# Block two's mixer of the second 256 tokens, run as two tiles of 128

## The chip, the cores and the metric

The kernel runs on one core of a Trainium2 chip. The metric is the device time of one execution in microseconds; lower is better. Times of before are the median of three runs.

## The reference, cut to what matters

Everything is float32, for 512 tokens of width 1024. Block one is a state-space and short-convolution mixer followed by PEER: each token looks up 128 experts, and each expert is one row of `peer_u` and one of `peer_v`:

```python
u = expert_u[eidx]
v = expert_v[eidx]
act = jax.nn.gelu(jnp.einsum('td,thkd->thk', xb, u).astype(jnp.float32), approximate=False)
return jnp.einsum('thk,thkd->td', (g * act).astype(v.dtype), v)
```

A final norm ends block one. Block two, the part that is changed, is:

```python
h = rmsnorm_2(x, pre_norm_mix[l])
proj = h @ w_in[l]                      # two gates of 1024, qa 512, ka, va, cq, ckv, kr
out_a = swa_sink_alibi_attention(...)   # 8 heads, window of 128 tokens
out_b = mla_attention(...)              # 8 heads, all earlier tokens, from a latent
merged = sigmoid(g_a) * (out_a @ w_o_a) + sigmoid(g_b) * (out_b @ w_o_b)
x = x + rmsnorm_2(merged @ w_out[l], post_norm_mix[l])
h2 = rmsnorm_2(x, pre_norm_mlp[l])
y = jnp.square(jax.nn.relu(h2 @ w_up[l])) @ w_down[l]
x = x + rmsnorm_2(y, post_norm_mlp[l])
```

Up to the residual is called the mixer here, the last three lines are the channel mixer.

## The kernel before, in words

The 512 tokens are worked on in two halves of 256, each of two tiles of 128 tokens. All 128 partitions of a tile hold one token each.

**The gather.** `Experts` (L1001 on) fetches the expert rows. One *set* is one expert row for each of the 128 tokens of a tile: 128 x 1024 floats, 0.524 MB, fetched by one indirect DMA that GpSimd (POOL) issues (L1050) into a ring of 16 slots, `expert_rows`. There are 512 sets for each half: for its first tile 128 sets of `peer_u`, each used by VectorE (DVE) in a dot product (`_dot`, L1124), then 128 of `peer_v`, each added into the sum (`_add`, L1134), then the same for its second tile. A tile is complete after its 256 sets (`_sum_up`). Between dots and adds stands one GELU on ScalarE (ACT), which `activate` issues. The slots come free as DVE uses them, so the gather goes as fast as DVE uses sets and DMA brings them, at most 16 sets ahead.

**Stages and the plan.** The other work is cut into stages. A stage begins on every engine with a wait until all four other queues have left the stage before (`enter`, `leave`, L114 is this wait). `plan(n)` gives the next stage n sets; DVE takes them in small portions inside the stage (`bg.use(dve, 3)` in norms and head stages, 4 for each step of attention at L2095, 6 at each of eight places of the output projection at L2166) and what is left over after `leave` (`use_rest`). Work after `leave` does not hold the next stage's other engines, but DVE reaches its own part of the next stage only afterwards. The first half's 512 sets run beside block one of the second half. The second half's 512 sets run beside block two of the first half: `PLAN_TWO` gives them to final norm 10, norm 14, projection 86, latent heads 44, attention 108, output projection 64, norm and residual 12, channel mixer's norm 16, and the rest, 158, to the channel mixer.

**Block two** is `block_two(half, ...)`, L447 on: `norm_turn` (final norm), `norm_turn` (norm and transposes), `project_two`, `latent_heads`, `attend`, `merge_two`, `norm_add`, and then `norm_turn`, `mlp`, `norm_add` for the channel mixer. It runs for the first half with the gather beside it and then for the second half with nothing beside it. `project_two` streams `w_in` in slabs of 1024 x 512 floats (2 MB) through two buffers; SyncE (SP) loads the next slab into a buffer when TensorE (PE) has done with it. The last 672 columns (keys, values and latents) come in a separate load, `rest`, of 2.7 MB. Weights of the queries and gates are the stationary operand and the tokens move, 256 columns at a time; for the latents the tokens are stationary and 512 weight columns move. `merge_two` loads `w_o_a`, `w_o_b` and two slabs of `w_out`, 2 MB each. In the trace each float32 matmul of the source shows as two instructions.

Of the kernel before, what the change touches and what calls it, by code (L numbers as in the profile page):

```python
# [21 lines left out]
TT = 2  # L22
# [9 lines left out]
PLAN_TWO = (10, 14, 86, 44, 108, 64, 12, 16)  # L32
# [57 lines left out]
def _program(nc, t, out, top):  # L90
# [225 lines left out]
    def first_slabs(tag, slots, weights, column):  # L316
# [3 lines left out]
        return [(slots[i], w[:, :, column + i * SLAB:column + (i + 1) * SLAB], landed[i]) for i in range(2)]  # L320
# [38 lines left out]
    with first:  # L359
# [22 lines left out]
        def block_one(half, buffers, lend, bg, plans):  # L382
# [33 lines left out]
            with ExitStack() as ctx:  # L416
# [5 lines left out]
                first += first_slabs("q", slab, t["peer_w_q"][0], 0)  # L422
# [24 lines left out]
    def block_two(half, seen, now, plans):  # L447

        x = part_h[half]
        plans = iter(plans)  # L450

        def plan():
            if now:
                now.plan(next(plans))

        plan()
        norm_turn("final_", x, None, None, 0, row_gain_dram=t["ln_final"].rearrange("(a d) -> a d", a=1), keep=x,
                  turn=False, bg=now, ready=(bg.complete, TT * (half + 1)))
        end_stage()
        with ExitStack() as ctx:  # L460
            gates2 = sbuf(ctx, "gates2", [P, 2 * KD, TOK])
            outs = sbuf(ctx, "attention_out", [P, (WA + HB * VB) // P, TOK])
            outA, outB = outs[:, 0:WA // P, :], outs[:, WA // P:, :]
            kaT, latent, kbT, values = seen[half]
            with ExitStack() as heads:
                qaT = sbuf(heads, "qaT", [P, WA // P, TOK])
                with ExitStack() as part:
                    xT = sbuf(part, "xT", [P, KD, TOK])
                    slab = [sbuf(part, f"in2_slab{i}", [P, KD, SLAB]) for i in range(2)]
                    first = first_slabs("in2", [s[:] for s in slab], t["w_in_2"][0], 0)  # L470
                    plan()
                    norm_turn("mix2_", x, small.mix2_gain, xT, 0, bg=now, ahead=first)
                    end_stage()
                    plan()
                    project_two(frame, slab_loader, xT, slab, [f[2] for f in first], gates2, qaT, kaT, latent,
                                outs[:].rearrange("p a (k n) -> p (a k) n", n=P).rearrange(
                                    "p (k j) n -> p k j n", j=KVA), now)
                    end_stage()
                qbT = sbuf(heads, "qbT", [QB, HB, TOK])
                plan()  # L480
                latent_heads(frame, ident, eps, small, (small_in, 16 * SMALL_LOADS), latent, qbT, kbT, values, half, now)
                end_stage()
                plan()
                attend(frame, (ident, identb, hidden), small, qaT, qbT, seen, outA, outB, half, now)
                end_stage()
            mixed2 = sbuf(ctx, "mixed2", [P, TT, D])
            plan()
            merge_two(frame, outA, outB, gates2, mixed2, now)
# [3 lines left out]
            end_stage()  # L492
        with ExitStack() as ctx:
# [3 lines left out]
            first = first_slabs("mlp", [s[:] for s in slab], t["w_up_2"][0], 0)  # L497
# [1108 lines left out]
O2_END = O2_KA + KVA * DA + LATENT  # L1606


def project_two(frame, slab_loader, xT, slab, landed, gates, qaT, kaT, latent, twice, bg):
# [3 lines left out]
    REST = O2_END - O2_KA  # L1613
    with ExitStack() as ctx:
        rest = sbuf(ctx, "in2_rest", [P, KD, REST])
        twice_ready = sem("ka_twice_ready")
        bank = [psum(ctx, f"in2_product{i}", [P, 2, TOK]) for i in range(4)]
        narrow = psum(ctx, "kr_product", [P, TT, ROPE])
        rest_in, product, drained, narrow_done = (
            sem(x) for x in ("in2_rest_in", "in2_product_done", "in2_drained", "kr_done"))  # L1620
        GATES, QA, KA = 8, 10, 11
# [10 lines left out]
        @block.tensor  # L1632
        def _(pe):
            enter(pe)
            def tiles(b, lhs):

                for j in range(2):
                    for k in range(KD):
# [702 lines left out]
```

## Time and profile before

| | us |
|---|---|
| median of 3 runs | 3125.3 |
| lowest and highest | 3116.25 and 3131.64 |
| profiled execution | 3135.11 |
| its span | 3133.3 |

Over the span PE is busy 75%, DVE 57%, ACT 16% and POOL 41%; 807.71 MB move, 258 GB/s on average, of which the gather's queue moves 536.94 MB. The trace tells where stages begin: SyncE issues the first load of each stage right after the common wait. The second half of block two without its channel mixer lies from 2586.8 to 2889.8 us.

### The profile page before, as it was taken

Reading aid. Unit: us, or ns where it says so; the run is one execution under the profiler, and the core shown is the slowest. Engines: PE = TensorE matmul, PEld = TensorE weight load, DVE = VectorE, ACT = ScalarE, POOL = GpSimd, SP = SyncE. Lnnn points to the kernel's source line nnn. Section 1 sums busy time; section 2 is a strip of 40 time slices with the busy share of each in tenths; the row PEclk is TensorE's granted clock in tenths of the full one; section 3 lists DMA queues with packets and bytes.
Section 4 is the critical chain, followed back from the end, with each engine's and each line's share of the span. In section 5 each row is a group of like instructions: output and inputs, shape, how many; then the busy total and the mean of one; then the engine's idle time right before and its main releaser. Section 6 shows DMA issues by size and latency. Waiting matters only on the chain. (4 is left out here: it accounts for less than half of the span.)

```text
span 3133.3 us, 26698 instructions
## 1 busy us (share of the span) xinstructions
PE 2357.5 (75%) x9260; PEld 1690.3 (54%) x9260; DVE 1790.5 (57%) x3562; ACT 511.2 (16%) x1333; POOL 1279.9 (41%) x1058
## 2 busy tenths in 40 slices
PE   6987899854788868887895761335378938787998
PEld 5846788554654547774652641114167417565863
DVE  2317110288988981853688789986876680352000
ACT  3412200111312220001121111100111001231100
POOL 0000000005775783662567877886886540000000
PEclk9998999987998989998997875557689979878999
DMA  5320444318999998996989999889899984003443
GB/s 139 135 81 1 148 143 152 128 54 318 403 402 353 406 384 323 358 371 264 335 287 364 412 410 346 287 280 348 319 410 414 416 354 181 20 30 120 153 150 112
DMA packets 292405, 807.71 MB, mean 258 GB/s; under 512 B 35744, under 2 KB 52128, under 8 KB 292272
## 3 DMA queue, kind: packets, MB, share of 16 engines
q0 software_dynamic: 147456, 536.94, 44.8%
q1 hardware_dynamic: 144816, 269.08, 23.5%
q8 instruction: 74, 1.21, 0.1%
q14 instruction: 59, 0.48, 0.0%
HBM read 803.84 MB, written 2.10 MB: 257 GB/s over the span
## 5 line engine op out<-in xcount | busy, mean ns | idle before, releaser
L1050 POOL DMA_INDIRECT expert_rows<-in_peer_u,chosen x512 | 677.4, 1323 | 972.9 <-DVE chosen L1582 700.1
L1050 POOL DMA_INDIRECT expert_rows<-in_peer_v,chosen x512 | 599.2, 1170 | 305.1 <-issue 138.0
L1124 DVE SCALAR_TENSOR_TENSOR expert_rows<-expert_rows,u 128x1024 f32<-128x1024 f32 x512 | 607.8, 1223 | 89.1 <-DMA expert_rows<-in_peer_u,chosen 83.7
L577 PE MATMUL product<-uT,in_slab 128*128 128x272 f32 (+1 forms) x1024 | 241.6, 392 | 83.3 <-DMA in_slab<-in_w_in 83.3
L1134 DVE SCALAR_TENSOR_TENSOR h<-expert_rows,expert_coef,h 128x1024 f32<-128x1024 f32 x198 | 255.0, 1288 | 33.8 <-DMA expert_rows<-in_peer_v,chosen 31.0
L1134 DVE SCALAR_TENSOR_TENSOR u<-expert_rows,expert_coef,u 128x1024 f32<-128x1024 f32 x193 | 248.7, 1289 | 35.8 <-DMA expert_rows<-in_peer_v,chosen 31.1
L577 PEld LDWEIGHTS product<-uT,in_slab 128*128 128x128 f32 x1024 | 194.0, 194 | 116.0 <-issue 81.3
L2279 PE MATMUL mlp_up<-mlp_xT,mlp_slab 128*128 128x256 f32 x1024 | 229.0, 387 | 16.4 <-DMA mlp_slab<-in_w_up 15.6
L1084 PE MATMUL expert_sum<-expert_rows,expert_diag 128*128 128x512 f32 x468 | 214.3, 607 | 19.9 <-ACT expert_diag L1071 15.4
L2279 PEld LDWEIGHTS mlp_up<-mlp_xT,mlp_slab 128*128 128x128 f32 x1024 | 198.7, 195 | 46.7 <-DMA mlp_slab<-in_w_up 16.3
L2289 PE MATMUL mlp_down<-mlp_slab,upT 128*128 128x512 f32 x512 | 221.3, 593 | 3.1 <-DMA mlp_slab<-in_w_down 3.1
L1247 PE MATMUL mix_product<-uT,mix_slab 128*128 128x258 f32 (+1 forms) x768 | 172.6, 388 | 9.2 <-DMA mix_slab<-in_w_in 8.7
L1247 PEld LDWEIGHTS mix_product<-uT,mix_slab 128*128 128x128 f32 x768 | 148.7, 194 | 32.9 <-issue 6.7
L2289 PEld LDWEIGHTS mlp_down<-mlp_slab,upT 128*128 128x128 f32 x512 | 96.8, 190 | 126.5 <-issue 118.9
L1639 PE MATMUL in_product<-xT,in_slab 128*128 128x256 f32 x640 | 145.6, 392 | 23.0 <-DMA in_slab<-in_w_in 22.2
L1084 PEld LDWEIGHTS expert_sum<-expert_rows,expert_diag 128*128 128x128 f32 x468 | 86.8, 192 | 123.7 <-issue 110.1
L1639 PEld LDWEIGHTS in_product<-xT,in_slab 128*128 128x128 f32 x640 | 125.9, 197 | 42.7 <-DMA in_slab<-in_w_in 21.3
L2227 DVE RECIPROCAL post_mlp_scale<-post_mlp_root 128x1 f32<-128x1 f32 x4 | 0.6, 158 | 227.1 <-DMA post_mlp_gain<-in_post_norm_mlp 227.1
L1976 PE MATMUL att_turned<-ident,probs 128*128 128x128 f32 x136 | 36.9, 367 | 123.2 <-ACT probsT L2024 115.0
L1237 PE MATMUL y_turned<-uT,mix_slab 128*128 128x256 f32 x512 | 116.0, 391 | 16.9 <-issue 12.8
L1247 PE MATMUL mix_product<-yT,mix_slab 128*128 128x256 f32 x512 | 114.8, 387 | 16.6 <-DMA mix_slab<-in_ssd_w_out 16.6
L602 PE MATMUL product<-in_slab,uT 128*128 128x512 f32 x256 | 115.1, 611 | 8.0 <-DMA in_slab<-in_w_in 5.6
(375 smaller groups left out, 3042.0 us busy)
## 6 DMA issues: line engine op xcount, KB each, us to landing
in_slab<-in_w_in SPq DMA_DIRECT2D x34, 2048.0 KB, 13.2
mix_slab<-in_w_in SPq DMA_DIRECT2D x20, 2048.0 KB, 10.2
mlp_slab<-in_w_up SPq DMA_DIRECT2D x16, 2048.0 KB, 15.3
mlp_slab<-in_w_down SPq DMA_DIRECT2D x16, 2048.0 KB, 10.9
mix_slab<-in_ssd_w_out SPq DMA_DIRECT2D x8, 2048.0 KB, 13.3
mix_slab<-in_sc_w_out SPq DMA_DIRECT2D x4, 2048.0 KB, 8.7
mix_slab<-in_w_o SPq DMA_DIRECT2D x4, 2048.0 KB, 11.8
expert_rows<-in_peer_w_q SPq DMA_DIRECT2D x4, 2048.0 KB, 11.2
```

The costliest lines, as they stand in the source:

```text
L577: ins = pe.matmul(bank[n % 4][:, 0:W], slab[s][:, k, c:c + P], uT[:, k, A:A + W], start=k == 0, stop=k == KD - 1)
L602: ins = pe.matmul(bank[n % 4][:], uT[:, k, at:at + P], slab[s % 2][:, k, :], start=k == 0, stop=k == KD - 1)
L1050: pool.indirect_dma_start(out=self.row(n), out_offset=None, in_=self.tables[0 if dot else 1], in_offset=bass.IndirectOffsetOnAxis(ap=picks ...
L1084: ins = pe.matmul(self.total[side][:], self.diag[:, k % self.DIAGS, :], self.row(unit)[:, side * 512:(side + 1) * 512], start=k == self.by ...
L1124: dve.scalar_tensor_tensor(self.row(n), self.row(n), 1.0, u, ALU.mult, ALU.mult, accum_out=dot).then_inc(self.rows_used, 1)
L1134: dve.scalar_tensor_tensor(o, self.row(n), coef, o, ALU.mult, ALU.add).then_inc(self.rows_used, 1)
L1237: ins = pe.matmul(turned[2 * s + q][:, j, :], slab[s][:, k, c:c + P], uT[:, k, own], start=k == 0, stop=k == KD - 1)
L1247: ins = pe.matmul(pair[r % 2][:, j, 0:w], lhs(j, k), rhs(k), start=k == 0, stop=k == k_tiles - 1)
L1639: ins = pe.matmul(bank[b][:, j, :], lhs(j, k), xT[:, k, :], start=k == 0, stop=k == KD - 1)
L1976: ins = pe.transpose(t_bank[u % 2][:, i * P:(i + 1) * P], p_[u % 4][:, i * P:(i + 1) * P], ident[:])
L2279: ins = pe.matmul(bank[n][:, j, :], up_slab[n // 2][:, k, c:c + P], xT[:, k, :], start=k == 0, stop=k == KD - 1)
L2289: ins = pe.matmul(down[2 * m + side][:], upT[:, k, m * P:(m + 1) * P], down_slab[s % 2][:, k % PER, side * 512:(side + 1) * 512], start=k ...
```

## The change

The first half keeps its form. For the second half the mixer is called once for each of its two tiles (`mix_two(first, T, ...)`, T tiles from tile `first`): tile 2 runs after the first half's channel mixer with the last gathered sets beside it, tile 3 after the gather. The second half's channel mixer then runs for both tiles together. So the second half's mixer weights are loaded twice, and the 512 sets are planned over three more parts: `PLAN_TWO` now gives 10, 14, 80, 30, 110, 50, 8 to the first half's mixer, 14 and 108 to its channel mixer, and 4, 6, 26, 10, 24, 12 and the last 6 to the stages of tile 2's mixer. `project_two` also has another order for all its calls: first everything that uses `rest`, then the slab of queries, then the four slabs of gates. In `mlp` the GELU is issued at pair 14 of 16, no longer at pair 8.

```diff
-PLAN_TWO = (10, 14, 86, 44, 108, 64, 12, 16)
+PLAN_TWO = (10, 14, 80, 30, 110, 50, 8, 14, 108, 4, 6, 26, 10, 24, 12)
...
-    def block_two(half, seen, now, plans):
+    def mix_two(first, T, seen, now, plan):
+
+        half, off = divmod(first, TT)
+        W = T * P
+        x = part_h[half][:, off:off + T, :]
         plan()
         norm_turn("final_", x, None, None, 0, row_gain_dram=t["ln_final"].rearrange("(a d) -> a d", a=1), keep=x,
-                  turn=False, bg=now, ready=(bg.complete, TT * (half + 1)))
+                  turn=False, bg=now, ready=(bg.complete, first + T))
...
     with ExitStack() as ctx:
+        plans = iter(PLAN_TWO + (2 * UNITS,))
+        plan = lambda: bg.plan(next(plans))
         seen = [keys_and_values(ctx)]
         with experts:
-            block_two(0, seen, bg, PLAN_TWO + (2 * UNITS,))
-        seen.append(keys_and_values(ctx))
-        block_two(1, seen, None, ())
+            mix_two(0, TT, seen, bg, plan)
+            mlp_two(0, bg, plan)
+            seen.append(keys_and_values(ctx))
+            mix_two(TT, 1, seen, bg, plan)
+        mix_two(TT + 1, 1, seen, None, lambda: None)
+        mlp_two(1, None, lambda: None)
...
             sp.dma_start(rest[:], w_in[:, :, O2_KA:O2_END]).then_inc(rest_in, 16)
-            slab_loader(sp, [s[:] for s in slab], landed, product, 2,
-                        [(lambda s: w_in[:, :, ds(s * SLAB, SLAB)], 4)])
-            sp.wait_ge(product, 6)
-            sp.dma_start(slab[0][:], w_in[:, :, O2_QA:O2_QA + SLAB]).then_inc(landed[0], 16)
+            for i in range(2, 5):
+                sp.wait_ge(product, GATES + 2 * (i - 2))
+                sp.dma_start(slab[i % 2][:], w_in[:, :, IN2_COLUMNS[i]:IN2_COLUMNS[i] + SLAB]).then_inc(landed[i % 2], 16)
...
             pe.wait_ge(rest_in, 16)
-            pe.wait_ge(twice_ready, KVA)
-            pe.wait_ge(drained, QA + 1)
-            tiles(QA % 4, lambda j, k: twice[:, k, j, :])
-            for m in range(TT):
-                n = KA + m
-                pe.wait_ge(drained, n + 1)
-                for k in range(KD):
-                    ins = pe.matmul(bank[n % 4][:].rearrange("p a b -> p (a b)"), xT[:, k, m * P:(m + 1) * P],
-                                    rest[:, k, KVA * DA:KVA * DA + 512], start=k == 0, stop=k == KD - 1)
-                ins.then_inc(product, 1)
-            for m in range(TT):
+            for m in range(T):
                 for k in range(KD):
                     ins = pe.matmul(narrow[:, m, :], xT[:, k, m * P:(m + 1) * P], rest[:, k, KVA * DA + 512:],
                                     start=k == 0, stop=k == KD - 1)
             ins.then_inc(narrow_done, 1)
+            pe.wait_ge(twice_ready, KVA)
+            tiles(0, lambda j, k: twice[:, k, j, :])
+            for m in range(T):
+                for k in range(KD):
+                    ins = pe.matmul(bank[LAT + m][:], xT[:, k, m * P:(m + 1) * P],
+                                    rest[:, k, KVA * DA:KVA * DA + 512], start=k == 0, stop=k == KD - 1)
+                ins.then_inc(product, 1)
+            for i in range(5):
+                pe.wait_ge(landed[i % 2], 16 * (i // 2 + 1))
+                for q in range(2):
+                    tiles(QA + 2 * i + q, lambda j, k: slab[i % 2][:, k, (2 * q + j) * P:(2 * q + j + 1) * P])
...
-                if bg and n == PAIRS // 2:
+                if bg and n == PAIRS - 2:
                     bg.activate(act)
```

**The rows of the order.** On VectorE, from the end of the first half's channel mixer into the second half. Before, the last adds and the sum of the last tile stand ahead of the channel mixer's residual, and the second half's final norm follows without sets:

```order
L1134 SCALAR_TENSOR_TENSOR h<-expert_rows,expert_coef,h 128x1024
L1134 SCALAR_TENSOR_TENSOR u<-expert_rows,expert_coef,u 128x1024
L1140 TENSOR_TENSOR h<-h,u 128x1024
L2220 UNCONDITIONAL_BRANCH
L2227 RECIPROCAL post_mlp_scale<-post_mlp_root 128x1
L2230 SCALAR_TENSOR_TENSOR post_mlp_term_627<-mlp_y,post_mlp_scale,post_mlp_gain 128x1024
```

Now, in the final norm and the norm of tile 2 that follow that residual:

```order
L266 RECIPROCAL final_scale<-final_root 128x1
L1140 SCALAR_TENSOR_TENSOR h<-expert_rows,expert_coef,h 128x1024
L1140 SCALAR_TENSOR_TENSOR u<-expert_rows,expert_coef,u 128x1024
L1140 SCALAR_TENSOR_TENSOR h<-expert_rows,expert_coef,h 128x1024
L271 SCALAR_TENSOR_TENSOR h<-h,final_scale,final_row_gain 128x1024
L1140 SCALAR_TENSOR_TENSOR u<-expert_rows,expert_coef,u 128x1024
L260 UNCONDITIONAL_BRANCH
L266 RECIPROCAL mix_scale<-mix_root 128x1
```

The adds of sets (L1134 before, L1140 now) have moved from in front of the residual into the stages of tile 2's mixer.

On TensorE, the projection of the second half. Before, 256 columns move and the slabs come first:

```order
L1639 MATMUL in_product_694<-xT,in_slab_667 128x256 x16
L1639 MATMUL in_product_695<-xT,in_slab_667 128x256 x16
L1639 MATMUL in_product_696<-xT,in_slab_668 128x256 x16
L1639 MATMUL in_product_697<-xT,in_slab_668 128x256 x16
L1639 MATMUL in_product_694<-xT,in_slab_667 128x256 x16
```

Now, for tile 2 (and once more, with other buffer numbers, for tile 3):

```order
L1659 MATMUL kr_product<-in_rest,xT 128x32 x8
L1653 MATMUL in_product_692<-xT,gates_662 128x128 x16
L1666 MATMUL in_product_693<-in_rest,xT 128x512 x8
L1653 MATMUL in_product_694<-xT,in_slab_666 128x128 x16
L1653 MATMUL in_product_695<-xT,in_slab_666 128x128 x16
L1653 MATMUL in_product_692<-xT,in_slab_667 128x128 x16
```

Each load of weights into the array now serves 128 moving columns, and the products of `rest` stand first.

## Rows read from the trace of the kernel before

**Rows 1.** The page, the span in 40 slices: DMA's busy share.
```profile
DMA  5320444318999998996989999889899984003443
```

**Rows 2.** The page, groups of instructions: one add of a set on VectorE.
```profile
L1134 DVE SCALAR_TENSOR_TENSOR h<-expert_rows,expert_coef,h 128x1024 f32<-128x1024 f32 x198 | 255.0, 1288 | 33.8 <-DMA expert_rows<-in_peer_v,chosen 31.0
```

**Rows 3.** Timeline of SyncE: start, duration, the load issued. Where stages begin.
```profile
1708.77 0.99 SPq L231 DMA_DIRECT2D in_slab<-in_w_in  x2
1726.20 0.37 SPq L1625 DMA_DIRECT2D in_rest<-in_w_in  x1
...
2538.92 0.34 SPq L2196 DMA_DIRECT2D post_mlp_gain<-in_post_norm_mlp  x1
...
2586.80 0.34 SPq L224 DMA_DIRECT2D final_row_gain<-in_ln_final  x1
2593.07 1.02 SPq L231 DMA_DIRECT2D in_slab<-in_w_in  x2
2601.02 0.37 SPq L1625 DMA_DIRECT2D in_rest<-in_w_in  x1
...
2694.93 0.37 SPq L1751 DMA_DIRECT2D w_q_b<-in_w_q_b  x1
...
2719.38 0.34 SPq L1938 DMA_DIRECT2D pos_row_i<-in_positions  x1
2812.44 0.38 SPq L2114 DMA_DIRECT2D out_slab<-in_w_o_a  x1
...
2880.97 0.34 SPq L2196 DMA_DIRECT2D post_mix_gain<-in_post_norm_mix  x1
2889.83 0.99 SPq L231 DMA_DIRECT2D mlp_slab<-in_w_up  x2
...
3120.94 0.34 SPq L2196 DMA_DIRECT2D post_mlp_gain<-in_post_norm_mlp  x1
```

**Rows 4.** Stretches: start:end length, busy time by engine, granted clock, DMA share, GB/s.
```profile
1726.00:1849.00 123.00, 100.42 (x416) 81.04 (x416) 95.65 (x157) 11.80 (x20) 99.83 (x77) 0.89 1.03 411
1945.00:2126.00 181.00, 58.64 (x167) 30.67 (x167) 166.84 (x275) 20.23 (x79) 150.51 (x101) 0.50 0.84 296
...
2140.00:2248.00 108.00, 60.26 (x192) 38.68 (x192) 80.00 (x135) 2.39 (x4) 73.10 (x50) 0.78 0.90 323
2290.00:2423.00 133.00, 117.81 (x512) 101.07 (x511) 90.86 (x113) 20.52 (x33) 100.19 (x84) 0.95 1.03 413
2423.00:2537.00 114.00, 111.22 (x256) 48.14 (x256) 79.58 (x63) 0.93 (x3) 66.55 (x62) 1.00 1.03 416
2537.00:2577.00 40.00, 0.00 (x0) 0.00 (x0) 37.80 (x30) 5.94 (x11) 17.29 (x16) 0.53 0.91 363
...
2812.00:2881.00 69.00, 58.28 (x193) 38.20 (x192) 8.56 (x13) 2.39 (x4) 0.00 (x0) 0.93 0.33 122
```

**Rows 5.** Timeline of VectorE: start, duration, operation, idle time before it.
```profile
2370.12 0.29 DVE L1111 TENSOR_TENSOR expert_coef<-expert_coef,weight 128x128 f32<-128x128 f32 x1 [15.41 <-ACT expert_coef L1098]
...
2577.23 1.23 DVE L1140 TENSOR_TENSOR h<-h,u 128x1024 f32<-128x1024 f32 x1
```

**Rows 6.** Timeline of TensorE, the end of the second half's projection.
```profile
2677.23 13.90 PE L1663 MATMUL in_product<-in_rest,xT 128*128 128x512 f32 x32
2690.96 3.65 PE L1668 MATMUL kr_product<-in_rest,xT 128*128 128x32 f32 x32
```

**Rows 7.** DMA, 2586 to 2890 us: queue total; loads with KB each, us to landing.
```profile
q1 hardware_dynamic: 10225, 24.25, 21.5%
...
in_slab<-in_w_in SPq DMA_DIRECT2D x5, 2048.0 KB, 7.6
...
in_rest<-in_w_in SPq DMA_DIRECT2D x1, 2688.0 KB, 12.6
```

**Rows 8.** DMA, 1693 to 1900 us, with the gather beside it.
```profile
in_rest<-in_w_in SPq DMA_DIRECT2D x1, 2688.0 KB, 31.3
```

**Rows 9.** Timeline of ScalarE: the first exponential of the second half's attention.
```profile
2728.08 0.51 ACT L2016 ACTIVATE probs<-biased,att_bias 128x257 f32<-128x257 f32 x1
```

More of the change, by code:

```diff
@@ L465, in block_two @@
+            latent, values = latent[:, off:off + T, :], values[:, off:off + T, :, :]
             with ExitStack() as heads:
-                qaT = sbuf(heads, "qaT", [P, WA // P, TOK])
+                qaT = sbuf(heads, "qaT", [P, WA // P, W])
                 with ExitStack() as part:
-                    xT = sbuf(part, "xT", [P, KD, TOK])
+                    xT = sbuf(part, "xT", [P, KD, W])
                     slab = [sbuf(part, f"in2_slab{i}", [P, KD, SLAB]) for i in range(2)]
-                    first = first_slabs("in2", [s[:] for s in slab], t["w_in_2"][0], 0)
+                    first_two = first_slabs("in2", [s[:] for s in slab], t["w_in_2"][0], IN2_COLUMNS)
@@ L492, in block_two, with mlp_two @@
             end_stage()
+    def mlp_two(half, now, plan):
+        x = part_h[half]
         with ExitStack() as ctx:
@@ L496, in block_two @@
             slab = [sbuf(ctx, f"mlp_slab{i}", [P, KD, SLAB]) for i in range(2)]
-            first = first_slabs("mlp", [s[:] for s in slab], t["w_up_2"][0], 0)
+            first = first_slabs("mlp", [s[:] for s in slab], t["w_up_2"][0])
             plan()
@@ L1606, with project_two @@
 O2_END = O2_KA + KVA * DA + LATENT
-def project_two(frame, slab_loader, xT, slab, landed, gates, qaT, kaT, latent, twice, bg):
+IN2_COLUMNS = (O2_QA, 0, SLAB, 2 * SLAB, 3 * SLAB)
+def project_two(frame, xT, slab, landed, gates, qaT, kaT, latent, T, bg):
     nc, t, sem, sbuf, psum, block, enter, leave, leave_sync = frame
@@ L1687, in _ @@
-            n = GATES
-            for dst in [qaT[:, 0:2, :], qaT[:, 2:4, :], kaT[:]]:
+            act.wait_ge(rest_in, 16)
+            for j in range(KVA):
+                act.activation(twice[:, :, j, :].rearrange("p k (a d) -> p k a d", a=2),
+                               rest[:, :, j * DA:(j + 1) * DA].unsqueeze(2).to_broadcast([P, KD, 2, DA]),
+                               ACT.Copy).then_inc(twice_ready, 1)
+            act.wait_ge(narrow_done, 1)
+            act.activation(latent[:, :, 512:], narrow, ACT.Copy)
@@ L1689, in _ @@
+            act.wait_ge(product, 1)
+            act.activation(kaT, both[0], ACT.Copy).then_inc(drained, 1)
+            for m in range(T):
+                act.wait_ge(product, LAT + m + 1)
+                act.activation(latent[:, m, 0:512], bank[LAT + m][:], ACT.Copy).then_inc(drained, 1)
+            for q in range(2):
+                n = QA + q
                 act.wait_ge(product, n + 1)
-                act.activation(dst, bank[n % 4][:], ACT.Copy).then_inc(drained, 1)
-                n += 1
@@ L1758, in _ @@
             n = 0
-            for m in range(TT):
+            for m in range(T):
                 for j, (a, w) in enumerate(((CQ, Q_LORA), (CKV, KV_LORA))):
@@ L1871, in _ @@
             pe.wait_ge(w_in, 32)
-            for m in range(TT):
+            for m in range(T):
                 for side in range(2):
@@ L1950, in scores @@
                 side = slice(h % 2 * DA, h % 2 * DA + DA)
-                for part in range(half + 1):
+                for part in range(len(seen)):
                     own = [k for k in ks if k // TT == part]
@@ L2043, in _ @@
             chain.wait()
-            for m in range(TT):
+            for m in range(T):
                 for k in range(2):
-                    at = max(half * TT + m - 1 + k, 0)
+                    at = max(first + m - 1 + k, 0)
                     chain.mark(dve.tensor_scalar(neg[:, m, k, :], row[:, at * P:(at + 1) * P], pos[:, m:m + 1], None,
@@ L2224, in _ @@
             dve.wait_ge(gain_in, 16)
-            for m in range(TT):
+            for m in range(T):
                 dve.wait_ge(rooted, m + 1)
```

192 lines of the change are left out of this document (85 added, 107 removed).

## The prediction

> **What bounds the kernel now.** I read the page's slices first, then SyncE's timeline for the stage borders, then stretches by stage. The DMA slices [rows 1] divide the kernel: from the tenth slice to the thirty-third the DMA engines are mostly 8 or 9 tenths busy, afterwards 0 to 4. That busy stretch is the gather. It ends at 2577.2 with the last tile's sum [rows 5], and 2586.8 is where the second half of block two starts [rows 3]. From there nothing runs beside it, 546.5 us to the end: mixer 303.0 (2586.8 to 2889.8), channel mixer 243.5.
>
> Inside the gather the limit changes from stage to stage [rows 4]. In the first half's projection DMA is full (411 GB/s, share 1.03). In attention it is VectorE, busy 166.8 of 181 us, while DMA falls to 296 GB/s. In the output projection, 2140 to 2248, neither is full: it is TensorE's own chain with VectorE in it. The channel mixer's matmuls end near 2537, but its sets last until 2577: 40 us in which TensorE does nothing.
>
> **The sum, on the profiled execution** (3135.1, which lies 9.8 above the median of 3125.3; I add the difference to the median).
>
> **1. The first half's mixer: -28.** Its plan, with the channel mixer's norm, falls from 354 sets to 316. At 1.29 us a set [rows 2] that is 49 us at most, and 0 at least. By stage: 6 sets fewer in the projection, where DMA is full, at 0.524 MB / 411 GB/s = 1.28 us: -7.7. 14 fewer in the latent heads, where the vector engine works alone: -18. Two more in attention: +2.6. 14 fewer in the output projection: nothing, because 48 sets still sit at its eight places and only those after `leave` go. Six fewer in the two norms: about -5.5. The new order of the projection puts TensorE behind `rest`, which landed 31.3 us after its issue [rows 8]. After that come 38 us of products, 14 us for the slab already there and three slabs at 15 each (6.95 MB had taken the 48.7 us from 1708.8 to that landing, so 2.1 MB take 15): 128 us instead of the 123 of the stretch. The cover is the transfer time: 80 sets and 13.2 MB of weights are 55.1 MB, 134 us at 411 GB/s. So this delay costs nothing while that cover stays, and 5 us without it.
>
> **2. The channel mixer's overhang: -36.** With 108 sets instead of 158 and 33.6 MB of weights the transfers need 90.2 MB / 413 GB/s = 218 us, less than the 247 us from 2290 to 2537. The GELU came 80 us into the stage before [rows 5], at pair 8 of 16; six pairs of 133 / 16 = 8.3 us later it comes some 130 us in. VectorE waited 15.4 us for it before; now it has 68 dots to do before it needs it, so the wait should be short, and the 40 adds behind it fit into the 114 us of the down projection. What is queued behind the GELU on ScalarE is the ReLU of the last two pairs; those are wanted only at the end of the down projection. So the post-norm stage starts at 2538.9 - 28 and takes 12.4, as the same stage does at the end of the kernel (3120.9 to 3133.3) [rows 3]. Tile 2 starts at 2523.3 instead of 2586.8: **-63.5** for both terms.
>
> **3. One tile's mixer alone.** From the second half's borders [rows 3], what 128 tokens need:
> - Projection, from the issue of the slabs: 101.9 before. `rest` lands 12.6 after its issue, 20.5 after the slabs' [rows 3, 7]. A matmul instruction of 32 moving columns takes 3.65 / 32 = 0.114 us, one of 512 takes 0.434 [rows 6]. The change's 128 columns aren't in these rows; the bounds are 0.114 and half of what 256 cost, and both agree (the 512 instructions of 256 columns in the first stretch of the channel mixer are busy 117.8 us [rows 4], half of 0.230 is 0.115). I take 0.114. Then 16 x 0.114, 32 x 0.114, 16 x 0.434 and 64 x 0.114 give 19.7, and 40.2 is reached. A slab is used in 7.3 and lands in 7.6 [rows 7], and SyncE reloads a buffer only after its last product, so the four slabs of gates take 30: **71**.
> - Latent heads 24.5 to 15.5; attention 93.1 to 53 (8.7 until the first exponential [rows 9] and the drain don't halve, and tile 3's heads see four blocks). Output projection 68.5 to 38.5: 58.3 of matmul [rows 4] halves, about 10 us for the first weights stay. Norms 15.2 to 11.
> Together 303 becomes **189: -114** in the tail.
>
> **4. Tile 2's mixer beside the gather: +259.5**, all of it new on the path. The bare chain is 186 (its latent heads see three blocks). To it come 88 sets:
> - Projection: with the gather beside it `rest` landed 48.7 after the slabs' issue (17.4 + 31.3) [rows 3, 8], against 20.5 without. Only 36 sets are asked for in these stages, so I take +20 between the bounds 0 and 28. Its 26 sets hide in TensorE's chain.
> - Final norm, latent heads: 3 and 9 sets that the stage's chain runs through: +4.5, +10.
> - Attention: 24 sets in six steps of four. Before, 27 such steps took 181 us [rows 4], 6.7 each; without sets the second half's 84 us after the first exponential are 35 steps of 2.4. 6 x 4.3, about +25.
> - Output projection: 12 sets in its first two places and their transfers beside the weights: +5 (0 to 15). The last six sets and the sum, 6 x 1.29 + 1.2, stand ahead of tile 3's final norm: +9.
> The extra weights are 24.25 MB [rows 7], 59 us at 411 GB/s; they flow while DMA would be idle and are not added again. POOL's queue keeps its 1024 gathers in their order.
>
> **Sum:** -63.5 + 259.5 - 114 = **+82**. On the median 3125.3 that is **3207**. The break-even is a tile 2 block of 63.5 + 114 = 178 us, and the bare chain alone is 186.
>
> **A rule of the skill that weighs on this.** In the second half's projection all TensorE's work ran in one piece. In the first half's, with waits for slabs, the granted clock was 0.89, in its output projection 0.78 against 0.93 in the second half's [rows 4]. My terms take durations at the upper level (2.4 GHz). The Trainium skill, "TensorE: Matmul & The Clock Gate", section "HAM oscillation", says that with 128 rows of tokens each block of matmuls becomes shorter than the wait for its weights, and the array falls to its lower clock every time; by that rule the time would come out as in the second rival. The trace agrees only in part: waits lowered the mean clock, they didn't halve it.
>
> **The rivals.**
> *Well covered (0.14).* No contention for `rest` and half of the vector engine's sets hide in other waits. The block is 211, the total +33: 3158. For it: the ring holds 16 sets ahead. Against: attention had VectorE 92% busy with sets.
> *The clock falls (0.06).* One tile's projection has 49 us of matmul by the prices above, its output projection 28.5. At the lower level (1.2 GHz) both double: +155 for two tiles, less about 25 that fills slab waits, +130: 3337. For it: 7.3 us of products between slabs that need 7.6. Against: the gaps are short in the tail, and a wait of some 10 us in the second half's output projection left 0.93.
> *No change (0.07).* Term 1 is worth its full 49 and tile 2 costs its bare 186: -84.5 + 186 - 114 = -12.5: 3113. It asks for every bound at once.
> *Faster: the transfers alone set the gather's end (0.08).* From 1693 the 512 sets, one channel mixer and now two mixers are 268.4 + 33.6 + 48.5 = 350.5 MB, at 411 GB/s 853 us: the gather and tile 2's mixer would be done at 2546. Then 189 + 243.5 follow: 2979 on the trace, 2971 on the median. It decides if tile 2's stages fit under the transfers of their 88 sets, which are 113 us. For it: DMA's share was 1.03 in three of the six gather stretches shown [rows 4]. Against: a bare chain of 186.
>
> **How the numbers follow.** The forecast has 0.65, its own range 3165 to 3250: terms 3 and 4 by their bounds (-33, +25) and 10 more for the clock. The range 3130 to 3255 takes in the covered case and the nearer part of no change; the transfers' case, the clock's and the rest of no change stay out, under 0.2. About 0.5%, 15.6 us, is what a measurement of this kernel can tell from no change. Slower 0.65 + 0.14 + 0.06 = 0.85, same 0.07, faster 0.08.
>
> **What the changed profile would show.** The first half's channel mixer's matmuls end near 2509 instead of 2537, tile 2's final norm starts near 2523, its last sum stands near 2780, tile 3's mixer is about 189 long, and the last 243.5 are unchanged. In tile 2's projection TensorE idles some 30 us or more before its first product, released by `rest`; in tile 2's attention VectorE is near full in the first six steps and DMA is mostly idle afterwards. A block for tile 2 under 178 us makes the prediction wrong in sign, one near 210 in size. Matmuls of 128 columns above 0.15 us, or a clock near 0.5 in tile 3's projection, would speak for the clock.

## The result and the profile after

| | before | after |
|---|---|---|
| median, us | 3125.3 | 3243.8 (4 runs) |
| lowest and highest | 3116.25 and 3131.64 | 3240.85 and 3256.09 |
| profiled execution, its span | 3135.1, 3133.3 | 3245.8, 3244.0 |
| megabytes moved | 807.71 | 832.04 |

The change makes the kernel slower: the ratio is 1.0375, with a 95% interval of 1.0349 to 1.0400. That is +118 us where +82 was forecast.

SyncE's timeline of the changed kernel shows the stage borders, as [rows 3] do for the kernel before (start, duration, the load issued):

```profile
1694.24 0.34 SPq L224 DMA_DIRECT2D final_row_gain<-in_ln_final  x1
...
2258.83 0.99 SPq L231 DMA_DIRECT2D mlp_slab<-in_w_up  x2
...
2521.51 0.34 SPq L2199 DMA_DIRECT2D post_mlp_gain<-in_post_norm_mlp  x1
...
2533.67 0.34 SPq L224 DMA_DIRECT2D final_row_gain<-in_ln_final  x1
2540.29 1.02 SPq L231 DMA_DIRECT2D in_slab<-in_w_in  x2
2549.34 4.89 SPq L1637 DMA_DIRECT2D in_rest<-in_w_in  x1
...
2801.88 0.34 SPq L224 DMA_DIRECT2D final_row_gain<-in_ln_final  x1
...
2998.24 1.00 SPq L231 DMA_DIRECT2D mlp_slab<-in_w_up  x2
```

Four differences give the whole. Tile 2 starts at 2533.7 instead of 2586.8: -53.1. Its mixer takes 268.2. Tile 3's takes 196.4 (2801.88 to 2998.24) in place of the 303.0 for both: -106.7. The tail is 245.8 instead of 243.5: +2.3. Together that is +110.7, the difference of the two spans. The other 8 us of the medians' difference come from the profiled execution before, which was 9.8 above its median; that of after is only 2.0 above.

The page's DMA slices, to be held against [rows 1]: in the 32nd to the 34th, under tile 2's mixer, they fall to 7, 5 and 6 tenths, so the last part of the gather no longer keeps the DMA engines full.

```profile
DMA  4320444429999997977899978898998756323443
```

TensorE's timeline in tile 2's projection (start, duration, operation, count, idle time before it and its releaser):

```profile
2588.05 3.59 PE L1659 MATMUL kr_product<-in_rest,xT 128*128 128x32 f32 x16 [39.27 <-DMA in_rest<-in_w_in]
2591.45 5.47 PE L1653 MATMUL in_product<-xT,gates 128*128 128x128 f32 x32
2596.76 7.03 PE L1666 MATMUL in_product<-in_rest,xT 128*128 128x512 f32 x16
2603.63 14.45 PE L1653 MATMUL in_product<-xT,in_slab 128*128 128x128 f32 x128
2618.60 14.56 PE L1653 MATMUL in_product<-xT,in_slab 128*128 128x128 f32 x128 [0.52 <-DMA in_slab<-in_w_in]
2634.31 7.41 PE L1653 MATMUL in_product<-xT,in_slab 128*128 128x128 f32 x64 [1.15 <-DMA in_slab<-in_w_in]
```

TensorE idles 39.3 us for `rest`, which landed 47.8 us after the slabs were issued. After that the products run with waits of 0.5 and 1.2 us only, at 14.45 / 128 = 0.113 us for 128 columns.

The stages of tile 2, then tile 3's mixer, as stretches (columns as in [rows 4]): mixer of tile 2, mixer of tile 3, and of tile 2 the projection, attention and output projection.

```profile
2533.67:2801.88 268.21, 136.25 (x775) 107.32 (x775) 154.63 (x255) 42.68 (x109) 82.22 (x72) 0.71 0.63 232
2801.88:2998.24 196.36, 138.85 (x783) 105.73 (x783) 49.98 (x170) 43.54 (x105) 0.00 (x0) 0.80 0.34 124
2540.29:2642.20 101.91, 54.22 (x392) 49.08 (x392) 41.77 (x35) 11.93 (x27) 35.16 (x34) 0.73 0.81 314
2668.15:2737.89 69.74, 37.23 (x192) 26.82 (x192) 57.26 (x128) 16.91 (x49) 30.63 (x25) 0.64 0.56 193
2737.89:2786.55 48.66, 33.49 (x160) 25.13 (x160) 18.97 (x24) 1.19 (x2) 2.67 (x2) 0.82 0.52 195
```

The two mixers have nearly the same TensorE work (136 and 139 us busy). They differ by 72 us, and what is added in tile 2 is the gather: 232 GB/s instead of 124, VectorE busy 155 us instead of 50.

### The profile page after: what moved, and what is told of

The parts are those of the page before. It is cut to its first block and busy times, and to the rows that moved or that the text cites. A ratio compares the mean times of both kernels' runs of the same rounds, so it can differ in the third digit from the quotient of the medians.

```text
span 3244.0 us, 27869 instructions
## 1 busy us (share of the span) xinstructions
PE 2391.9 (74%) x9740; PEld 1729.6 (53%) x9740; DVE 1791.3 (55%) x3613; ACT 526.5 (16%) x1374; POOL 1294.9 (40%) x1058
## 2 busy tenths in 40 slices
DMA packets 302635, 832.04 MB, mean 256 GB/s; under 512 B 35984, under 2 KB 52368, under 8 KB 302496
## 3 DMA queue, kind: packets, MB, share of 16 engines
q0 software_dynamic: 147456, 536.94, 43.7%
q8 instruction: 78, 1.28, 0.2%
## 5 line engine op out<-in xcount | busy, mean ns | idle before, releaser
L1056 POOL DMA_INDIRECT expert_rows<-in_peer_v,chosen x512 | 612.3, 1196 | 456.3 <-DVE h L1140 226.0
L1140 DVE SCALAR_TENSOR_TENSOR h<-expert_rows,expert_coef,h 128x1024 f32<-128x1024 f32 x198 | 254.4, 1285 | 21.5 <-DMA expert_rows<-in_peer_v,chosen 18.3
L1140 DVE SCALAR_TENSOR_TENSOR u<-expert_rows,expert_coef,u 128x1024 f32<-128x1024 f32 x193 | 248.4, 1287 | 29.7 <-DMA expert_rows<-in_peer_v,chosen 24.2
L1090 PE MATMUL expert_sum<-expert_rows,expert_diag 128*128 128x512 f32 x468 | 213.8, 606 | 19.9 <-ACT expert_diag L1077 15.4
L1653 PE MATMUL in_product<-xT,in_slab 128*128 128x128 f32 (+1 forms) x960 | 146.6, 315 | 15.1 <-DMA in_slab<-in_w_in 15.1
L1653 PEld LDWEIGHTS in_product<-xT,in_slab 128*128 128x128 f32 x960 | 135.6, 194 | 27.3 <-DMA in_slab<-in_w_in 16.6
```

The source lines that it names most:

```text
L1056: pool.indirect_dma_start(out=self.row(n), out_offset=None, in_=self.tables[0 if dot else 1], in_offset=bass.IndirectOffsetOnAxis(ap=picks ...
L1090: ins = pe.matmul(self.total[side][:], self.diag[:, k % self.DIAGS, :], self.row(unit)[:, side * 512:(side + 1) * 512], start=k == self.by ...
L1140: dve.scalar_tensor_tensor(o, self.row(n), coef, o, ALU.mult, ALU.add).then_inc(self.rows_used, 1)
L1653: ins = pe.matmul(both[n % 4][:, j, :], lhs(j, k), xT[:, k, :], start=k == 0, stop=k == KD - 1)
```

## The experiments

The slowdown has three possible causes: the split itself, the new order of the projection that came with it, and tile 2's place beside the gather. The next kernels take them apart.

**Split, both tiles after the gather.** The plan and the GELU's place are those of before; the new order stays.

```diff
-PLAN_TWO = (10, 14, 80, 30, 110, 50, 8, 14, 108, 4, 6, 26, 10, 24, 12)
+PLAN_TWO = (10, 14, 86, 44, 108, 64, 12, 16)
...
-            mix_two(TT, 1, seen, bg, plan)
+        mix_two(TT, 1, seen, None, lambda: None)
         mix_two(TT + 1, 1, seen, None, lambda: None)
...
-                if bg and n == PAIRS - 2:
+                if bg and n == PAIRS // 2:
```

> The second half's mixer tile by tile, but both tiles after the gather, with the sets planned as before the change (and the GELU at pair 8 again); the projection keeps its new order. Theory (each price by its own part: new order about 18 us in the first half, the split itself the rest): the first half is 18 later, then two one-tile mixers of about 190 and 196 us stand for the 303 of before: 3125 + 18 + 83 = 3226, so running tile 2 beside the gather gained nothing against this. Rival A (the split is cheap, the cost of the change is the gather's contention with tile 2): about 3150. Rival B (the new order is the main cost): about 3170, and x2 as slow.

Measured: 3214.1 us, ratio to before 1.0259 (1.0237 to 1.0281): nearest to the theory's 3226, and 12 less. SyncE's borders in this kernel: tile 2's final norm, tile 3's, the channel mixer.

```profile
2581.99 0.34 SPq L224 DMA_DIRECT2D final_row_gain<-in_ln_final  x1
...
2774.71 0.34 SPq L224 DMA_DIRECT2D final_row_gain<-in_ln_final  x1
...
2972.34 0.99 SPq L231 DMA_DIRECT2D mlp_slab<-in_w_up  x2
```

Two mixers of one tile take 192.7 and 197.6 us, together 390.3, where one of two tiles took 303.0. Most of the slowdown is there without any overlap. Putting tile 2 beside the gather, with the plan and the GELU's place that belong to it, then cost another 30 us.

**New order only.** The second half's mixer is whole and stands after the gather.

```diff
-            mix_two(TT, 1, seen, bg, plan)
-        mix_two(TT + 1, 1, seen, None, lambda: None)
+        mix_two(TT, TT, seen, None, lambda: None)
```

(with the plan and the GELU's place of before, as above)

> The mixer of the second half whole again and the sets planned as before; of the change only the new order of the projection is left, in both halves. Theory: in the first half TensorE waits some 31 us for the last columns and ends the projection 25 us later, of which VectorE's sets cover a part: +18; in the second half the first product waits some 12 us for those columns: +12. 3125 + 30 = 3155. Rival A (contention): 3125 to 3135, since the order is covered. Rival B (order is the main cost): over 3180.

Measured: 3148.0 us, ratio 1.0065 (1.0043 to 1.0088), 20 us above the 3128.1 of before, measured beside it. The theory had 30. Its borders:

```profile
1691.96 0.34 SPq L224 DMA_DIRECT2D final_row_gain<-in_ln_final  x1
...
2266.93 0.99 SPq L231 DMA_DIRECT2D mlp_slab<-in_w_up  x2
...
2576.66 0.34 SPq L224 DMA_DIRECT2D final_row_gain<-in_ln_final  x1
...
2897.09 0.99 SPq L231 DMA_DIRECT2D mlp_slab<-in_w_up  x2
```

The first half's mixer takes 575.0 us, to the tenth what it took before (1693.25 to 2268.28): with the plan of before the order is free there, where the theory had +18. In the second half the mixer takes 320.4 instead of 303.0: +17.4, with no gather to hide the wait.

**The old order in the first half alone**, the rest as changed. `rest` is still loaded as before; in the first half everything that uses it comes last again.

```diff
+SLABS_FIRST = lambda T: T == TT
...
-    LAT, QA, GATES = 1, 1 + T, 3 + T
+    late = SLABS_FIRST(T)
+    LAT, QA, GATES = (11, 0, 2) if late else (1, 1 + T, 3 + T)
+    KA = 10 if late else 0
...
+            if not late:
+                of_rest()
             for i in range(5):
                 pe.wait_ge(landed[i % 2], 16 * (i // 2 + 1))
                 for q in range(2):
                     tiles(QA + 2 * i + q, lambda j, k: slab[i % 2][:, k, (2 * q + j) * P:(2 * q + j + 1) * P])
+            if late:
+                of_rest()
```

> The changed kernel, but the first half's projection in the order of before (slabs first, the last columns last); tiles 2 and 3 keep the new order. Theory: the first half's projection is 25 us shorter and the end comes 15 to 18 us earlier: 3244 - 16 = 3228. Rival A (the delay of the first projection was covered by the sets): 3240 to 3244. Rival B: under 3200.

Measured: 3232.3 us, ratio 1.0336 (1.0313 to 1.0360), 11.5 less than the change: between the theory's 3228 and rival A's 3240. Its borders:

```profile
1691.53 0.34 SPq L224 DMA_DIRECT2D final_row_gain<-in_ln_final  x1
...
1846.76 0.37 SPq L1781 DMA_DIRECT2D w_q_b<-in_w_q_b  x1
...
1889.87 0.34 SPq L1968 DMA_DIRECT2D pos_row_i<-in_positions  x1
2111.82 0.38 SPq L2146 DMA_DIRECT2D out_slab<-in_w_o_a  x1
...
2234.63 0.99 SPq L231 DMA_DIRECT2D mlp_slab<-in_w_up  x2
```

Here the first half's mixer takes 543.1 us: 31.9 less than before, while the changed kernel's takes 564.6 (1694.24 to 2258.83), only 10.4 less. In the changed kernel TensorE's row for the first product of that projection, and those of the slabs behind it:

```profile
1757.35 7.01 PE L1659 MATMUL kr_product<-in_rest,xT 128*128 128x32 f32 x32 [32.04 <-DMA in_rest<-in_w_in]
1764.17 9.49 PE L1653 MATMUL in_product<-xT,gates 128*128 128x256 f32 x32
1773.49 13.90 PE L1666 MATMUL in_product<-in_rest,xT 128*128 128x512 f32 x32
1787.22 27.79 PE L1653 MATMUL in_product<-xT,in_slab 128*128 128x256 f32 x128
1820.55 29.34 PE L1653 MATMUL in_product<-xT,in_slab 128*128 128x256 f32 x128 [5.53 <-DMA in_slab<-in_w_in]
1855.91 16.61 PE L1653 MATMUL in_product<-xT,in_slab 128*128 128x256 f32 x64 [6.02 <-DMA in_slab<-in_w_in]
```

It ends at 1872.5. While TensorE waits, neither slab buffer comes free: the third slab is issued at 1801.2, when the first has been used, where before it was on its way from 1742.8.

**The plan of before in the first half, new order kept.** This fills the fourth corner.

```diff
-PLAN_TWO = (10, 14, 80, 30, 110, 50, 8, 14, 108, 4, 6, 26, 10, 24, 12)
+PLAN_TWO = (10, 14, 86, 44, 108, 64, 12, 16, 70, 4, 6, 26, 10, 24, 12)
```

> The changed kernel (3243.8 us) with the first half's mixer on the plan of before (10, 14, 86, 44, 108, 64, 12, 16), and the 38 sets that stand there again taken out of the channel mixer (70 instead of 108); 88 beside tile 2 as in the change. Theory A (the new order's delay and the 38 sets lie beside each other in the first half, so that either is paid for by the other): the first half's mixer takes 575 us instead of 564.6, the channel mixer with 38 sets fewer loses 5 to 10 of its 262.7, and the total stays at 3240 to 3248. Theory B (my prediction's: the 38 sets were worth 28 us there whatever the order): the total goes up by 20 or more, 3262 to 3272.

Measured: 3253.4 us, ratio 1.0420 (1.0395 to 1.0445), so 9.6 above the change: nearer to theory A, but outside its range.

```profile
1695.47 0.34 SPq L224 DMA_DIRECT2D final_row_gain<-in_ln_final  x1
...
2266.42 0.99 SPq L231 DMA_DIRECT2D mlp_slab<-in_w_up  x2
...
2526.56 0.34 SPq L2199 DMA_DIRECT2D post_mlp_gain<-in_post_norm_mlp  x1
```

The first half's mixer takes 570.9 and the channel mixer 260.1 (262.7 in the change). The other experiments' traces repeat each of the four corners, so the first half's mixer can be read with its scatter:

| first half's mixer, us | old order | new order |
|---|---|---|
| plan of before | 575.0, 569.0 | 575.0, 569.4, 570.9 |
| fewer sets | 543.1, 548.7 | 564.6, 563.6 |

Fewer sets are worth 20 to 32 us with the old order and 5 to 11 with the new one. The order costs nothing with the plan of before and 15 to 21 with the new one; the medians give 11.5 for it (3243.8 against 3232.3). Each eats part of the other, and the borders say where (each row from one pair of traces):

| the new order adds, us | norms and projection | latent heads | attention | rest of the mixer |
|---|---|---|---|---|
| with the plan of before | +23.6 | -16.7 | -3.9 | -3.2 |
| with fewer sets | +23.7 | -9.0 | +4.2 | +2.6 |

The projection gets 24 us longer either way. VectorE uses sets during that time, and finds fewer of them left in the latent heads. Its dot products in the stretch of the latent heads, in this order: before, new order only; then with fewer sets the old order in the first half, and the change:

```profile
L1124 DVE SCALAR_TENSOR_TENSOR expert_rows<-expert_rows,u 128x1024 f32<-128x1024 f32 x23 | 27.8, 1228 | 3.7 <-DMA expert_rows<-in_peer_u,chosen 3.2
```

```profile
L1129 DVE SCALAR_TENSOR_TENSOR expert_rows<-expert_rows,u 128x1024 f32<-128x1024 f32 x9 | 10.5, 1221 | 0.0
```

```profile
L1130 DVE SCALAR_TENSOR_TENSOR expert_rows<-expert_rows,u 128x1024 f32<-128x1024 f32 x17 | 20.5, 1231 | 3.4 <-DMA expert_rows<-in_peer_u,chosen 3.2
```

```profile
L1130 DVE SCALAR_TENSOR_TENSOR expert_rows<-expert_rows,u 128x1024 f32<-128x1024 f32 x9 | 10.5, 1220 | 0.0
```

With the plan of before 14 sets leave the latent heads, with fewer sets 8; in either case 9 are left. That accounts for the -16.7 and the -9.0, at some 1.2 us a set. The differences behind them, in attention and the rest, are partly scatter and are not explained by a run.

**Split with the old order everywhere**, both tiles after the gather and the plan of before:

```diff
-SLABS_FIRST = lambda T: T == TT
+SLABS_FIRST = lambda T: True
```

> The split with both tiles after the gather and the plan of before (3214 us with the new order), but in the projections of both tiles, and of the first half, the slabs' products come first and those of the rest last, as before. If the new order's wait for the rest is part of what the split costs (TensorE waited 14.5 us for it in tile 3): 10 to 14 us less per tile, 3186 to 3194. If the wait only moves to the later slabs, since the rest's 2.5 MB stand ahead of slab 3 in either order: 3205 to 3214. The split would then cost 60 to 90 us against 3125 of before in either case, more than all that the order can give.

Measured: 3185.2 us, ratio 1.0196 (1.0174 to 1.0218), 29 less than the split with the new order: the first theory, a little beyond its range. Borders of tile 2, tile 3 and the channel mixer, and TensorE's first slabs:

```profile
2578.76 0.34 SPq L224 DMA_DIRECT2D final_row_gain<-in_ln_final  x1
...
2758.57 0.34 SPq L224 DMA_DIRECT2D final_row_gain<-in_ln_final  x1
...
2941.59 0.99 SPq L231 DMA_DIRECT2D mlp_slab<-in_w_up  x2
```

```profile
2591.29 17.40 PE L1661 MATMUL in_product<-xT,in_slab 128*128 128x128 f32 x128 [2.78 <-DMA in_slab<-in_w_in]
2610.47 14.56 PE L1661 MATMUL in_product<-xT,in_slab 128*128 128x128 f32 x128 [1.78 <-DMA in_slab<-in_w_in]
```

The waits shrink to 2.8 and 1.8 us. The two mixers take 179.8 and 183.0, still 59.8 more than the 303.0 of the whole one. By the borders of both tiles against those of before, 23.0 of that lie in the projection, 7.8 in the latent heads, 8.1 in attention, 12.5 in the output projection and 8.3 in the norms: no stage halves.

**`rest` ahead of the slabs**, one stage earlier for tiles 2 and 3 (the first half keeps the old order, as in the run with the old order there alone):

```diff
+                    early = T == 1 and (sbuf(part, "in2_rest", [P, KD, O2_END - O2_KA]), sem("in2_rest_in", keep=True))
+                    loads = list(first_two)
+                    if early:
+                        loads.insert(0, (early[0][:], t["w_in_2"][0].rearrange("(k p) n -> p k n", p=P)[:, :, O2_KA:O2_END],
+                                         early[1]))
...
-                    norm_turn("mix2_", x, small.mix2_gain, xT, 0, bg=now, ahead=first_two)
+                    norm_turn("mix2_", x, small.mix2_gain, xT, 0, bg=now, ahead=loads,
```

> As x3, and for tiles 2 and 3 the load of the last 672 columns is issued one stage earlier, ahead of the two slabs. Theory: TensorE's wait before its first product of tile 2 (39 us) falls to about 10, tile 2 gains 28 and tile 3, where nothing contends, 11: x3 - 39, about 3189. Rival A (contention for DMA as such, whatever the order of the loads): the slabs come as much later as these columns come earlier, x3 - 10 at most. Rival C (TensorE's clock, cooled by the wait): more than 45 less than x3.

Measured: 3216.6 us, ratio 1.0270 (1.0238 to 1.0303). That is 15.7 under the kernel it builds on, where the theory had 39 and rival A 10 at most. By the borders tile 3's mixer gained 10.3 (187.1 for 197.4), nearly the 11 of the theory, and tile 2's only 10.2 (263.9 for 274.0) instead of 28. TensorE in tile 2:

```profile
2549.51 3.60 PE L1678 MATMUL kr_product<-in_rest,xT 128*128 128x32 f32 x16 [11.29 <-DMA in_rest<-in_w_in]
...
2576.65 9.04 PE L1670 MATMUL in_product<-xT,in_slab 128*128 128x128 f32 x64 [4.01 <-DMA in_slab<-in_w_in]
2592.69 9.86 PE L1670 MATMUL in_product<-xT,in_slab 128*128 128x128 f32 x64 [7.00 <-DMA in_slab<-in_w_in]
2605.59 17.36 PE L1670 MATMUL in_product<-xT,in_slab 128*128 128x128 f32 x128 [3.04 <-DMA in_slab<-in_w_in]
```

The wait for `rest` falls from 40.1 to 11.3, but 14.1 come back as waits for slabs, and the products between them take 9.0 to 9.9 for a slab instead of 7.3: the granted clock in the slabs' stretch is 0.85, against 1.00 in the changed kernel, where they ran in one piece. So beside the gather the transfers are the limit of that stage, whichever of them TensorE waits for.

**24 sets of tile 2's attention moved to its projection:**

```diff
-PLAN_TWO = (10, 14, 80, 30, 110, 50, 8, 14, 108, 4, 6, 26, 10, 24, 12)
+PLAN_TWO = (10, 14, 80, 30, 110, 50, 8, 14, 108, 4, 6, 50, 10, 0, 12)
```

> The changed kernel, but of the 88 sets beside tile 2 the 24 of attention's tail are used in the projection (50 there instead of 26, none after attention's own). Changed kernel: 3243.8 us. Theory A (in the projection TensorE waits for transfers, and the gather's rows share them): the 24 sets bring 24 x 0.52 MB = 12.6 MB more beside the slabs, the projection grows by 15 to 25 us, attention shrinks by 19 to 25 (24 x 1.04 us), total 3238 to 3250. Theory B (VectorE stands idle there and the transfers have room): the projection keeps its 102 us and attention loses 19: 3225.

Measured: 3246.5 us (3226.5 to 3258.9 in six runs), ratio 1.0402 (1.0371 to 1.0432), theory A. Projection and attention of tile 2 as stretches:

```profile
2534.69:2656.93 122.24, 58.19 (x392) 53.05 (x392) 72.46 (x59) 11.91 (x27) 61.29 (x58) 0.71 0.92 364
2682.97:2732.04 49.07, 39.29 (x192) 28.37 (x192) 28.86 (x104) 16.78 (x49) 0.93 (x1) 0.67 0.05 17
```

Against the changed kernel the projection grew by 20.3 us and attention shrank by 20.7: 0.85 us a set in either. In the projection TensorE's waits for slabs grew from 1.7 to 17.1 us, while its wait for `rest` stayed (40.2 for 39.3), so there the price is that of transfers. In attention VectorE was busy 28.9 us instead of 57.3. Of the places for these sets only this one was tried.

**The other way: TensorE takes part of the adds**, in the kernel before, without any split. In the first half's attention VectorE was busy 220 of 241 us (the expectation says 235), so 25 of 100 adds (2 of 8), then 37 (3 of 8), go through the diagonal products that this kernel already uses elsewhere. The expectations say 26 and 38; the edit gives 25 and 37, and so many diagonals stand in the traces.

```diff
+    IN_ATTENTION = (1, 5)
...
+        self.tensor_units += [n for n in range(UNITS + 156, UNITS + 2 * SLOTS) if n % 8 in self.IN_ATTENTION]
...
+        if bg:
+            bg.share_with_tensor(ctx, psum)
...
+                if bg:
+                    bg.tensor_sums(pe, 4 * (u + 1))
...
+                if bg:
+                    bg.diagonals(act, 4 * (u + 1))
```

(`IN_ATTENTION = (1, 3, 5)` in the second)

> The kernel before, but TensorE sums 26 of the 100 additions that fall into the first half's attention (2 of 8), through diagonal matrices as it does elsewhere in this kernel. Kernel before: 3125 us. Theory A (VectorE is the bound of that stage: it is busy 235 of its 241 us): 26 x 1.29 = 33 us less, of which the last diagonal's waits take some: 3095 to 3105. Theory B (GpSimd's issue of the gathers is the bound as well: 143 issues of 1.42 + 0.26 us fill the same 241 us): at most 10 us less, 3115 to 3125.

> As the run with 2 of 8, with 3 of 8 (38 additions to TensorE). Theory A: 38 x 1.29 = 49 us of VectorE less, transfers (143 sets of 0.52 MB at 411 GB/s are 183 us) do not stop it before 183: 3080 to 3090. Theory B: no better than 2 of 8, 3110 to 3125.

Measured: 3118.1 us, ratio 0.9984 (0.9970 to 0.9997), and 3115.7 us, ratio 0.9977 (0.9964 to 0.9989), against 3124.3 of before, measured beside them. Theory B for both in size, though 3 of 8 is a little better. Attention itself took 240.8 us before, then 230.3 and 228.8. The gather's issues on GpSimd from 1900 to 2100 us (count, busy, mean ns, idle before and its releaser), before and with 3 of 8:

```profile
L1050 POOL DMA_INDIRECT expert_rows<-in_peer_v,chosen x116 | 165.9, 1430 | 43.2 <-issue 35.1 <-DVE expert_rows L1124 8.2
```

```profile
L1052 POOL DMA_INDIRECT expert_rows<-in_peer_v,chosen x120 | 153.8, 1282 | 36.6 <-issue 36.3 <-PE expert_sum L1086 0.3
L1052 POOL DMA_INDIRECT expert_rows<-in_peer_u,chosen x8 | 9.2, 1144 | 2.4 <-issue 2.4
```

GpSimd hardly ever waits for a free row in either: 8.2 of 200 us before, 0.3 with 3 of 8. With 3 of 8 it is TensorE that waits for rows:

```profile
PE expert_sum L1086 <- DMA expert_rows<-in_peer_v,chosen: 76.1, 14, 40.6
```

Of these 76.1 us, 40.6 are one wait, ahead of the first such row. VectorE in turn waits 42 us for TensorE's scores. DMA's share is 0.91 there, with 331 GB/s, so the transfers are not full. All this fits GpSimd's own pace as the limit, 128 issues in 200 us after and 116 before; no run changed that pace by itself. GpSimd's issues became shorter (1.43 to 1.28 us) while VectorE was busy 155 of the 200 us instead of 188; that the one causes the other wasn't tested either. The version with 3 of 8 is the fastest of all here, by 0.2% over the kernel before.

## Why the prediction was right in sign and short in size

The medians of four kernels add up to the change. The split in the old order: 3185.2 - 3124.3 = +61. The new order everywhere: 3214.1 - 3185.2 = +29. Tile 2 beside the gather with the new plan: 3243.8 - 3214.1 = +30. The kernel before, measured beside each of them, had medians from 3124.3 to 3128.1, so each step is good to some 4 us. The forecast's terms give 186 + 189 - 303 = +72 for the first two steps together and 259.5 - 186 - 63.5 = +10 for the third.

The forecast was 36.5 too low. Against it stand +17.6 in term 1, -8.2 in term 2, +7.4 in term 3, +8.7 in term 4, +2.3 in the tail and +1 ahead of the change; the last 7.8 are the profiled execution before, whose distance from its median was carried over to the changed kernel. The slower direction came from the forecast's own reason, a tile 2 block above the break-even of 178 us. That term 2 hides half of term 1's miss is luck.

**Term 1, the first half's mixer: forecast -28, measured -10.4.** This is the step that failed. The saving itself was about right: with the old order the same plan gave -31.9 against before, and 20 at least over the traces of the table above. It came in other stages than forecast: nothing in the projection (-7.7 forecast), and -26.1 in latent heads and attention together (-15.4 forecast). In the latent heads of before DMA's share was 0.98, so VectorE did not work alone there, as the forecast had it. What failed is the sentence "this delay costs nothing while that cover stays". The delay was forecast as 5 us (128 for 123) and is 24: from 1725.9 the new projection took 146.6. The products of `rest` took 30 us for the 24 assumed, since the first 64 ran slower after the idle time (granted clock 0.65 from 1757 to 1774), and the last three slabs took 57.5 for 45, because they landed 19 to 20 us after their release and not 15. That is 13 us more than the cover of 134 us of transfers. With the plan of before the cover would be 142 by the same sum, also less than 147, and yet the order cost nothing there; so the cover of one stage was the wrong measure. The delay is won back by sets in the stages behind it: 14 dots in the latent heads with the plan of before, 8 with the new one, which had taken sets out there. The forecast counted those sets only as a gain.

**Term 2, the channel mixer's overhang: forecast -36, measured -43.7.** The borders give it: 2258.8 to 2533.7 is 274.8 where 318.5 stood before. The GELU came later, as the change has it, and VectorE waited 7.5 us for it instead of 15.4. TensorE's last product of the down projection ended at 2519, 260 us after the stage's first load; forecast were 2509 and the 269 of before. Tile 2 started 53.1 earlier; 63.5 were forecast.

**Term 3, one tile alone: forecast 189, measured 196.4** (192.7 for tile 2 without gather). Projection 73.9 for 71, latent heads 16.9 for 15.5, attention 54.3 for 53, output projection 39.8 for 38.5, norms 11.5 for 11. The miss of 7 is spread over all stages.

**Term 4, tile 2's block: forecast 259.5, measured 268.2.** By stage, forecast and measured: projection 91 and 101.9; latent heads 25.5 and 26.0; attention 75 and 69.7; output projection 43.5 and 48.7; final norm, last norm, last sets and sum 24.5 and 21.9. The projection is the most mis-sized part, by 10.9; the output projection is 5.2 above and attention 5.3 below. I took +20 of bounds 0 and 28, arguing that only 36 sets are asked for. But the plan doesn't spread them over the stages: GpSimd issued 34 sets' rows in the 47.8 us until `rest` had landed, and the DMA engines moved 401 GB/s. From 2603 to 2642, while TensorE worked, neither GpSimd nor VectorE did anything, and DMA's share was 0.49. So `rest` landed at 47.8 us, almost the upper bound (48.7). Moving `rest` forward, or 24 sets backward, confirmed that transfers and not their order are the limit there.

**The rivals.** *The clock falls* did not come: 128 columns took 0.113 us, as priced at the upper level, and the granted clock was 1.00 from 2603 to 2642. The Trainium skill ("TensorE: Matmul & The Clock Gate", "HAM oscillation") lets the array drop where each block of matmuls is shorter than the wait for the next weights. Here the blocks were longer: 14.5 us of products stood between waits of 0.5 and 1.2 us, so these rows don't contradict it; behind the one long wait, of 39.3 us, the granted clock was 0.77 from 2588 to 2603. With `rest` moved forward, blocks of 9.0 to 9.9 us stood behind waits of 4 to 7 us, still longer than the waits; there the clock's mean fell to 0.85. *Well covered*, *no change* and *faster* all asked for a tile 2 block of 211 or less. Its 268 left them no room.

The overlap itself can be summed from the borders, counted from the start of the first half's mixer. The 88 sets beside tile 2 cost 268.2 - 192.7 = 75.5 us there. Taking them out ahead of it let tile 2 start 44.6 us earlier than in the split without overlap (839.4 us after that start for 884.1). With the old order in the first half it was 64.8 earlier (819.3), against 81.3 that the sets then cost in tile 2 (274.0). So the overlap loses in both, by 31 and 17 us, as the medians say (+30, and 3232.3 - 3214.1 = +18).

## What to carry over

Splitting a stage whose weights have to be fetched again is priced first without any overlap, as one run: here it cost 61 us, more than the 40 us that TensorE stood idle at the gather's end. A delay may be won back by background work that waits behind it; if the same change takes that work out, count the delay. And work that moves from one busy stage into another is only worth the difference of what it costs in them: 24 sets cost 20 us in the projection and 21 in attention.

## What was not expected of the hardware

- The weights of a stage share the DMA engines with the gather badly: 6.95 MB of slabs and `rest` needed 47.8 us beside it, about 145 of the 401 GB/s moved in that time, although only 36 sets are planned up to the end of that stage; 34 of them were issued just then. Alone the weights needed 20.5 [rows 3, 7].
- After a wait of 32 us for `rest`, 32 products of 32 columns took 7.01 us and 32 of 256 took 9.49; the same in the second half of the kernel before took 3.65 [rows 6], and the slabs' 128 of 256 right behind ran at 0.217 each. After the 39.3 us wait in tile 2, 16 of 32 columns took 3.59, the same 0.22 each.
- Relieving VectorE of 37 of 100 adds shortened the stage by 12 us only; VectorE was then busy 155 of 200 us, and GpSimd still issued without waiting for free rows.
